# Both feed-forwards of a layer take x times the norm's weights, and the reciprocal root is multiplied in behind the products

## The chip, the core and the metric

The kernel runs on one core of a Trainium2 chip. The core has a matrix engine (TensorE, PE in the profile, with its weight loads as PEld), a vector engine (VectorE, DVE), an activation engine (ScalarE, ACT), GpSimd (POOL) and SyncE (SP). Here SP and POOL only issue transfers for most of the time. The engines run their own queues and meet at semaphores. The metric is the device time of one execution in microseconds; lower is better.

## The reference

Two layers (`DEPTH` = 2) work on 288 tokens: 256 of a prompt and 4 each of 8 samples. x has 1024 features. What matters here is the beginning and the end of a layer:

```
h = rmsnorm(x, lp['ffn1_norm'])
x = x + 0.5 * swiglu(h, lp['ffn1_wg'], lp['ffn1_wu'], lp['ffn1_wd'])
h = rmsnorm(x, lp['mix_norm'])
u = h @ lp['w_in']
...
x = x + merged @ lp['w_out']
h = rmsnorm(x, lp['ffn2_norm'])
x = x + 0.5 * swiglu(h, lp['ffn2_wg'], lp['ffn2_wu'], lp['ffn2_wd'])
gate = jax.nn.sigmoid(rmsnorm(x, lp['ple_norm']) @ lp['ple_gate'])
x = x + gate * (p.astype(x.dtype) @ lp['ple_proj'])
```

`rmsnorm(x, w)` is x times w divided by the root of the mean square over a token's 1024 features. `swiglu(h, wg, wu, wd)` is (silu(h wg) times h wu) wd, with 2816 hidden features. Between mix norm and `w_out` lie a recurrent mixer, a short convolution and a sparse attention over cached keys; the change does not touch them but for where their parameters lie.

## The kernel before

All activations lie with features on the 128 partitions and the 288 tokens along the row: x is eight *columns* `x[:, i, :]` of 128 x 288 (`DC` = 8). A product is 128 x 128 weights times one column, and a *tile* is one bank of PSUM, 128 output features of 288 tokens.

Weights come as *slabs* of 128 x 2048 through a ring of five (`ring`), loaded by SP in a fixed order, `NSLAB` = 117 a layer. A slab is freed (`slab_used`) when TensorE has used it. Most products are made with three passes in a rounded format (`dense3`): a slab is *split* into a rounded half (`slab_r`, three places, written by ScalarE in `split`) and the rest (written into the ring by VectorE in its own `split`), and so is every activation: `h_r` is the rounded half of `h` by ScalarE, and `rest` (line 1615) subtracts it on VectorE to leave the low half. The products are rounded x rounded, rounded x low, low x rounded. So a slab's use of two tiles is 2 x 8 x 3 = 48 products.

PSUM's eight banks are two rings of four: `ringA`, whose tiles ScalarE frees, and `ringV`, whose tiles VectorE frees.

A norm goes so: ScalarE squares the columns, TensorE multiplies them with a matrix of ones (`norm`, eight products in full fp32) so that each partition has the sum, VectorE makes mean plus epsilon (line 1618), ScalarE takes the root (1222), VectorE the reciprocal (1622), then column by column VectorE makes x times weight times reciprocal root (1626), ScalarE rounds (1228), VectorE subtracts (1615) and TensorE starts.

A feed-forward (`ffn`) then has eleven pairs of slabs: the first of a pair gives two tiles of the gate (ring A), the second two tiles of the up projection (ring V). Its first pair is made column by column, four tiles at once, as columns of `h` come: 8 columns x 4 tiles x 3 = 96 products, called the first block below. ScalarE takes SiLU from a gate tile in PSUM into `hid` (1236), VectorE multiplies by the other tile (1637), rounds (1639) and subtracts (1615), then both engines split two slabs. Twelve slabs of the down projection follow, and VectorE adds to x (1648), after which ScalarE squares the columns for the next norm.

Ahead of the second feed-forward stands the loop over x: TensorE makes the tiles of `w_out`, VectorE adds them to x (2150), ScalarE squares (into `ob`, `oc`), one slab is split for every two columns. Ahead of the next layer stands the gate loop: ScalarE takes a sigmoid from a tile (1570), VectorE multiplies by the embedding (2160) and adds to x (2162), again one slab for two columns. Each engine's order is the order of its code. At a layer's start VectorE waits for all five small parameter transfers of POOL (`params_in`, line 477; the norms' weights are in `prm`, the last transfer is `scv`).

Of the kernel before, what the change touches and what calls it, by code (L numbers as in the profile page):

```python
# [30 lines left out]
ALU = mybir.AluOpType  # L31
# [4 lines left out]
P = 128  # L36
# [103 lines left out]
class Lane:  # L140
# [20 lines left out]

    def own(self):

        name, n = self.last
        return self.sems(name), n
# [17 lines left out]
def build(nc, io, marks, found):  # L183
    ctx = ExitStack()
    with ctx:
# [28 lines left out]
        prm = sb("prm", P, NPARAM)  # L214
# [76 lines left out]
        assert c.at <= kv_at and d.at <= kv_at  # L291
        kvring = Carve(kv_at)(4, 1024)
# [137 lines left out]
        def _(eng):  # L430
            sp = Lane(eng, sems, marks, found)
            for dst, src in ((x[:, :, :], io["x"]), (cst[:, 0:4 * P], io["const"][:, 0:4 * P])):
                eng.dma_start(dst, src).then_inc(*sp.up("inputs_in", 16))
            eng.dma_start(pages[:, :], io["pages"]).then_inc(*sp.up("pages_in", 16))
# [8 lines left out]
            def body(L):  # L443

                slabs(L, 0, 4)
# [19 lines left out]
        def _(eng):  # L465
# [4 lines left out]
            def body(L):  # L470
                eng.wait_ge(*po.own())
                eng.wait_ge(*po.after("layer_ready"))
                for dst, src in ((prm[:, :], io["prm"]), (ptk[:, :, :].rearrange("p a t -> p (a t)"), io["p"]),
# [29 lines left out]
        def _(eng):  # L503
            pe = Lane(eng, sems, marks, found)
            state = {"slab": 0, "split": 0, "A": 0, "V": 0, "last": None}
            eng.wait_ge(*pe.next("inputs_in", 32))
# [49 lines left out]
            def dense3(s, nk, cols, j, src, kind, k0=0, start=True, stop=True, out=None, at=0, ready=None, m=P, only=None):  # L556
# [4 lines left out]
                x_r, x_b = as_r(src[0][:, :, :]), as_r(src[1][:, :, :])  # L561
                for kk_ in range(nk) if only is None else (only,):
# [3 lines left out]
                    mm(ps[0:m, 0:T], w_r[:, kk_, c_], x_r[:, k0 + kk_, :], start=start and kk_ in (0, only), stop=False)  # L566
                    mm(ps[0:m, 0:T], w_r[:, kk_, c_], x_b[:, k0 + kk_, :], start=False, stop=False)
                    mm(ps[0:m, 0:T], w_b[:, kk_, c_], x_r[:, k0 + kk_, :], start=False, stop=stop and kk_ in (nk - 1, only))
                return ps

            def norm(at=sq):
                ps = use("V")
                for i in range(DC):
                    eng.wait_ge(*pe.after("squares"))
                    mm(ps[:, 0:T], C("ones"), at[:, i, :] if at is sq else at[i // 4][:, i % 4, :], start=i == 0, stop=i == DC - 1)
                last().then_inc(*pe.up("bankV_full"))

            def ffn(at=sq):
                norm(at)
                tiles = []  # L580
                for kind in "AV":
                    s = slab3()
                    tiles += [(kind, use(kind), s, i) for i in range(2)]
                for kk_ in range(DC):
                    eng.wait_ge(*pe.after("h_ready"))
                    for kind, ps, s, i in tiles:
                        dense3(s, DC, 256, i, (h_r, h), kind, start=kk_ == 0, stop=kk_ == DC - 1, out=ps, only=kk_)
                        if kk_ == DC - 1:
                            last().then_inc(*pe.up(f"bank{kind}_full"))
# [1718 lines left out]
```

## Time and profile before

| | |
|---|---|
| median of 3 runs | 2405.37 us (2404.85 to 2406.77) |
| the profiled execution | 2404.79 us, its span 2403.1 us |
| TensorE | busy 2174.5 us |
| VectorE | busy 1331.5 us |
| ScalarE | busy 832.7 us |
| mean granted clock of TensorE | 0.934 |

The page gives busy times and the costliest groups of instructions. The timeline gives instructions with their start and length, and in square brackets how long the engine stood still before one and what released it. Windows give an engine's work and the granted clock within a stretch. All times are counted from the span's start.

### The profile page before, as it was taken

The page shows a single profiled execution, that of the slowest core. Times are in us where ns is not written, and L with a number is a line of the kernel's source. Part 1 is how long each engine was busy: PE and PEld are TensorE (multiplying, and loading weights), DVE is VectorE, ACT ScalarE, POOL GpSimd, SP SyncE. Part 2 cuts the span into 40 slices and gives each one's busy share as a digit, 9 for nine tenths or more (in the row PEclk, how much of TensorE's full clock was granted, in tenths as well). Part 3 has the DMA queues.
Part 4 walks back from the last instruction along what each step waited for, and adds up shares of the span by engine and source line. Part 5 has one row for each costly group of instructions (what it writes and reads, how often), then busy time and mean ns, then how long its engine had stood idle before and what let it go on. Part 6 is the DMA issues. An engine that isn't in the chain of part 4 may idle for free. (4 is left out here: it accounts for less than half of the span.)

```text
span 2403.1 us, 38183 instructions
## 1 busy us (share of the span) xinstructions
PE 2174.5 (90%) x15176; PEld 1898.6 (79%) x15176; DVE 1331.5 (55%) x1994; ACT 832.7 (35%) x1161; POOL 243.7 (10%) x414
## 2 busy tenths in 40 slices
PE   5999888789999698999989999868899978989998
PEld 5999886325687698999989999843257858989998
DVE  3554466795543656454655544667854435555545
ACT  3333433224120444333433334333232214443333
POOL 1000002453100000000010000035441000000000
PEclk9999998899995899999999999988899958999999
DMA  5445333375400244444444454324663002435452
GB/s 216 169 172 177 135 129 95 92 228 163 173 19 3 106 176 157 158 166 171 158 146 169 172 175 141 123 87 114 180 201 135 19 21 106 181 140 189 158 178 88
DMA packets 118676, 335.50 MB, mean 140 GB/s; under 512 B 18050, under 2 KB 75523, under 8 KB 87907
## 3 DMA queue, kind: packets, MB, share of 16 engines
q1 hardware_dynamic: 97618, 286.21, 34.3%
q0 software_dynamic: 17312, 41.78, 5.8%
q10 hardware_dynamic: 3568, 5.07, 0.6%
q8 instruction: 121, 1.98, 0.3%
q14 instruction: 57, 0.46, 0.1%
HBM read 327.93 MB, written 5.07 MB: 139 GB/s over the span
## 5 line engine op out<-in xcount | busy, mean ns | idle before, releaser
L516 PE MATMUL bank<-arena_r 128*128 128x288 f32 x4176 | 1116.0, 299 | 74.7 <-DVE h_r L1615 41.3
L516 PE MATMUL bank<-arena_r,ring_r 128*128 128x288 f32 (+1 forms) x3472 | 1029.8, 297 | 0.0
L516 PEld LDWEIGHTS bank<-arena_r 128*128 128x128 f32 x4176 | 753.0, 190 | 83.4 <-DVE h_r L1615 47.6
L516 PE MATMUL bank<-h_r,arena_r 128*128 128x288 f32 (+1 forms) x2448 | 731.2, 299 | 0.0
L1610 DVE TENSOR_TENSOR ring_r<-ring,arena_r 128x2048 fp32r<-128x2048 f32 x228 | 516.6, 2289 | 315.0 <-ACT arena_r L1212 292.5
L516 PEld LDWEIGHTS bank<-arena_r,ring_r 128*128 128x128 f32 (+1 forms) x3472 | 661.9, 191 | 0.0
L1212 ACT ACTIVATE arena_r<-ring 128x2048 fp32r<-128x2048 f32 x228 | 433.4, 1912 | 364.0 <-PE bank L516 350.0
L516 PEld LDWEIGHTS bank<-h_r,arena_r 128*128 128x128 f32 (+1 forms) x2448 | 468.3, 191 | 0.9
L516 PE MATMUL bank<-arena 128*128 128x128 f32 (+14 forms) x2472 | 339.8, 335 | 80.8 <-DVE arena L1741 20.8
L516 PEld LDWEIGHTS bank<-arena 128*128 128x128 f32 (+8 forms) x2472 | 234.4, 186 | 172.9 <-issue 49.2
L1637 DVE TENSOR_TENSOR arena<-bank,arena 128x288 f32<-128x288 f32 x88 | 40.2, 457 | 268.3 <-PE bank L516 227.8
L516 PE MATMUL bank<-ring,arena 128*32 128x256 f32 (+1 forms) x704 | 177.2, 438 | 11.9 <-DMA ring<-in_k 6.2
L516 PEld LDWEIGHTS bank<-ring,arena 128*32 128x32 f32 x704 | 71.4, 109 | 110.4 <-issue 29.7
L417 POOL DMA_DIRECT2D ring<-in_k x96 | 68.5, 713 | 705.2 <-issue 358.3
L1236 ACT ACTIVATE arena<-bank 128x288 f32<-128x288 f32 x88 | 36.0, 410 | 185.9 <-PE bank L516 185.9
L417 POOL DMA_DIRECT2D ring<-in_v x128 | 69.1, 540 | 132.3 <-PE bank L519 49.1
L399 POOL DMA_DIRECT2D arena<-in_ki x128 | 67.8, 529 | 114.7 <-issue 62.0
L516 PE MATMUL bank<-tmp,cst 128*128 128x288 f32 (+3 forms) x172 | 42.2, 472 | 35.3 <-ACT tmp L1217 20.6
L516 PEld LDWEIGHTS bank<-tmp,cst 128*128 128x128 f32 (+3 forms) x172 | 26.6, 199 | 46.0 <-issue 21.9
L1464 ACT ACTIVATE arena<-bank 128x512 f32<-128x512 f32 x56 | 32.4, 596 | 75.4 <-PE bank L516 64.7
L516 PE MATMUL bank<-h,ring 128*128 128x288 f32 x192 | 57.7, 460 | 0.0
L516 PEld LDWEIGHTS bank<-h,ring 128*128 128x128 f32 x192 | 40.6, 217 | 20.7 <-issue 8.9
(290 smaller groups left out, 1674.1 us busy)
## 6 DMA issues: line engine op xcount, KB each, us to landing
ring<-in_w SPq DMA_DIRECT2D x234, 1024.0 KB, 4.9
ring<-in_v POOLq DMA_DIRECT2D x128, 128.0 KB, 3.1
ring<-in_v SPq DMA_DIRECT2D x128, 128.0 KB, 2.9
ring<-in_k SPq DMA_DIRECT2D x96, 128.0 KB, 3.7
ring<-in_k POOLq DMA_DIRECT2D x96, 128.0 KB, 3.6
arena<-in_ki POOLq DMA_DIRECT2D x128, 32.0 KB, 2.0
arena<-in_ki SPq DMA_DIRECT2D x128, 32.0 KB, 2.0
arena<-in_k SPq DMA_DIRECT2D x32, 128.0 KB, 3.5
```

The lines of the kernel that those rows point to most:

```text
L399: eng.dma_start(kiring[half(odd), slot, PAGE * p:PAGE * (p + 1)], one(io["ki"][bass.ds(at, 1)])).then_inc(*ln.up(f"{who}_kiblock_in{slot}" ...
L417: eng.dma_start(dst, src).then_inc(*ln.up(f"{who}_kvblock_in{home_of[n]}", 16))
L516: state["last"] = nc.tensor.matmul(out, lhsT, rhs, start=start, stop=stop, skip_group_check=True)
L1212: a(as_r(slab_r[:, m_ % ROUNDED, :]), ring[:, SPLIT[m_] % SLOTS, :], ACT.Copy).then_inc(*ac.up("act_step"))
L1236: a(hid[:, j, :], ps[:, 0:T], ACT.Silu).then_inc(*ac.up("bankA_free"))
L1464: a(nm[hh][name][:, :, :].rearrange("p a b -> p (a b)"), take(), ACT.Copy).then_inc(*ac.up("bankA_free"))
L1610: tt(as_r(w_), w_, as_r(slab_r[:, m_ % ROUNDED, :]).bitcast(F32), ALU.subtract).then_inc(*ve.up("dve_step"))
L1637: tt(hid[:, j, :], take()[:, 0:T], hid[:, j, :], ALU.mult).then_inc(*ve.up("bankV_free"))
```

## The change

The reciprocal root is one number a token, so it can be multiplied in behind a product over the features. Now the columns that both feed-forwards take are x times the norm's weights (`feed`, VectorE), rounded (`round_chunk`, ScalarE) and split (`low`, VectorE) as soon as each column of x is finished. TensorE makes the products of columns 0 to 5 for the first block's four tiles, then the eight products with ones, then columns 6 and 7. VectorE multiplies the gate tile by `rstd` out of PSUM, ScalarE takes SiLU in place, VectorE multiplies by `rstd` once more (for the up projection's part) and then by the other tile. VectorE thus frees the gate's banks of ring A. `prm` holds both layers' parameters and is loaded at the start behind x; the ones and the page table come behind slab 0; VectorE waits for the other parameters only behind the first feed-forward. At the program's start the roundings of columns and slabs are interleaved. The mix norm and the last norm (`ple`) are as before.

TensorE:

```diff
+            def draw():
+
+                ps = use("A")
+                drawn.append((ps, 4 + state["A"]))
+                return ps
+
+            def ffn(name, L):
+                low, rounded = fed[name]
+                sums = draw()
                 tiles = []
...
                 for kind in "AV":
                     s = slab3()
-                    tiles += [(kind, use(kind), s, i) for i in range(2)]
-                for kk_ in range(DC):
+                    tiles += [(kind, draw() if kind == "A" else use("V"), s, i) for i in range(2)]
+                    for kk_ in range(DC - 2):
+                        if kind == "A":
+                            eng.wait_ge(*pe.after("h_ready"))
+                        chunk(kk_, tiles[-2:])
+                if name == "ffn1" and L == 0:
+                    eng.wait_ge(*pe.next("ones_in", 16))
+                for i in range(DC):
+                    eng.wait_ge(*pe.after("squares"))
+                    mm(sums[:, 0:T], C("ones"), (ob, oc)[i // 4][:, i % 4, :], start=i == 0, stop=i == DC - 1)
+                last().then_inc(*pe.up("bankA_full"))
+                pe.mark("sum_full")
+                for kk_ in (DC - 2, DC - 1):
                     eng.wait_ge(*pe.after("h_ready"))
```

VectorE:

```diff
+            def feed(i, L_, name):
+
+                eng.wait_ge(*ve.own())
+                ts(fed[name][0][i], x[:, i, :], par(L_, name, i), None, ALU.mult).then_inc(*ve.up("dve_step"))
+                ve.mark("h_chunk")
+
+            def low(i, name):
+
+                eng.wait_ge(*ve.after("h_rounded"))
+                rest(fed[name][0][i], fed[name][1][i])
+                ve.mark("h_ready")
...
+            def ffn():
+                eng.wait_ge(*ve.after("sum_full"))
+                inverse_root(drawn_bank(), "bankA_free")
+                for j2 in range(0, FC, 2):
+                    for j in (j2, j2 + 1):
+                        eng.wait_ge(*ve.after("gate_full"))
+                        tt(hid[:, j, :], drawn_bank()[:, 0:T], rstd[:, :], ALU.mult).then_inc(*ve.up("bankA_free"))
+                        ve.mark("scaled")
+                    for j in (j2, j2 + 1):
+                        eng.wait_ge(*ve.after("silu"))
+                        tt(hid[:, j, :], hid[:, j, :], rstd[:, :], ALU.mult).then_inc(*ve.up("dve_step"))
...
                 for j in range(DC):
                     tt(x[:, j, :], take()[:, 0:T], x[:, j, :], ALU.add).then_inc(*ve.up("bankV_free"))
                     ve.mark("x_ready")
+                    feed(j, L, "ffn2")
+                    if j:
+                        low(j - 1, "ffn2")
+                    if j == DC - 1:
+                        low(j, "ffn2")
                     if j % 2:
                         split(1)
```

ScalarE:

```diff
+            def feed(i, name):
+                round_chunk(i, name)
+                square(i, (ob, oc))
...
                 for j in range(4):
-                    square(2 * j, (ob, oc))
-                    square(2 * j + 1, (ob, oc))
+                    feed(2 * j, "ffn2")
+                    feed(2 * j + 1, "ffn2")
                     split(1)
-                norm()
                 ffn()
...
                         ac.mark("gate_ready")
+                        if L + 1 < DEPTH and 2 * cp + j:
+                            feed(2 * cp + j - 1, "ffn1")
                     split(1)
+                if L + 1 < DEPTH:
+                    feed(DC - 1, "ffn1")
```

What this does to the order of instructions is shown at three places. On TensorE at layer 0's second feed-forward, before, the products with ones stand right behind the last of `w_out` (`tmp_r` is the merged branches' low half) and ahead of every product with `h`:

```order
L516 MATMUL bank<-arena_r 128x288
L516 MATMUL bank<-tmp_r,arena_r 128x288
L516 MATMUL bank<-arena_r,ring_r 128x288
L516 MATMUL bank<-ob,cst 128x288 x4
L516 MATMUL bank<-oc,cst 128x288 x4
L516 MATMUL bank<-arena_r 128x288
L516 MATMUL bank<-h_r,arena_r 128x288
L516 MATMUL bank<-arena_r,ring_r 128x288
```

Now they stand behind 72 products of the first block and ahead of the last 24:

```order
L528 MATMUL bank<-arena_r 128x288
L528 MATMUL bank<-h_r,arena_r 128x288
L528 MATMUL bank<-arena_r,ring_r 128x288
L528 MATMUL bank<-ob,cst 128x288 x4
L528 MATMUL bank<-oc,cst 128x288 x4
L528 MATMUL bank<-arena_r 128x288
L528 MATMUL bank<-h_r,arena_r 128x288
L528 MATMUL bank<-arena_r,ring_r 128x288
```

On VectorE in the loop over x ahead of it, before, two additions (`x<-bank,x`) and one slab (`ring_r`) alternate, then comes the norm:

```order
L2150 TENSOR_TENSOR x<-bank,x 128x288 x2
L1610 TENSOR_TENSOR ring_r<-ring,arena_r 128x2048
L1618 TENSOR_SCALAR rstd<-bank 128x288
L1622 RECIPROCAL rstd<-rstd 128x288
L1626 SCALAR_TENSOR_TENSOR h<-x,prm,rstd 128x288 x3
L1615 TENSOR_TENSOR h_r<-h,arena_r 128x288
```

Now each addition has its column's scaling (line 1687) and the subtraction of the column before (line 1675) behind it:

```order
L2247 TENSOR_TENSOR x<-bank,x 128x288
L1687 TENSOR_SCALAR h<-x,prm 128x288
L1675 TENSOR_TENSOR h_r<-h,arena_r 128x288
L2247 TENSOR_TENSOR x<-bank,x 128x288
L1687 TENSOR_SCALAR h<-x,prm 128x288
L1675 TENSOR_TENSOR h_r<-h,arena_r 128x288
L1670 TENSOR_TENSOR ring_r<-ring,arena_r 128x2048
```

The norm's scaling moved from behind the root into this loop. On VectorE inside a feed-forward, before, a pair of tiles is two times three operations on `hid` (it lies in `arena`) and two slabs:

```order
L1637 TENSOR_TENSOR arena<-bank,arena 128x288
L1639 CAST arena_r<-arena 128x288
L1615 TENSOR_TENSOR arena_r<-arena,arena_r 128x288
L1637 TENSOR_TENSOR arena<-bank,arena 128x288
L1639 CAST arena_r<-arena 128x288
L1615 TENSOR_TENSOR arena_r<-arena,arena_r 128x288
L1610 TENSOR_TENSOR ring_r<-ring,arena_r 128x2048 x2
```

Now four operations with `rstd` stand ahead of them:

```order
L1721 TENSOR_TENSOR arena<-bank,rstd 128x288 x2
L1725 TENSOR_TENSOR arena<-arena,rstd 128x288 x2
L1728 TENSOR_TENSOR arena<-bank,arena 128x288
L1730 CAST arena_r<-arena 128x288
L1675 TENSOR_TENSOR arena_r<-arena,arena_r 128x288
L1728 TENSOR_TENSOR arena<-bank,arena 128x288
L1730 CAST arena_r<-arena 128x288
L1675 TENSOR_TENSOR arena_r<-arena,arena_r 128x288
L1670 TENSOR_TENSOR ring_r<-ring,arena_r 128x2048 x2
```

## Rows read from the trace of the kernel before

**Rows 1.** The page's first part: busy time, share of the span, instructions
```profile
PE 2174.5 (90%) x15176; PEld 1898.6 (79%) x15176; DVE 1331.5 (55%) x1994; ACT 832.7 (35%) x1161; POOL 243.7 (10%) x414
```

**Rows 2.** Waits of TensorE: total us, times, longest us
```profile
PE bank L516 <- DVE h_r L1615: 41.3, 6, 9.9
```

**Rows 3.** Timeline of PE at layer 0's second feed-forward: start, duration, instructions
```profile
944.75 2.10 PE L516 MATMUL bank<-ob,cst 128*128 128x288 f32 x8
946.69 2.10 PE L516 MATMUL bank<-oc,cst 128*128 128x288 f32 x8
954.84 0.58 PE L516 MATMUL bank<-arena_r 128*128 128x288 f32 x1 [6.04 <-DVE h_r L1615]
```

**Rows 4.** Windows of PE behind that gap: length, busy, granted clock, DMA
```profile
954.84:959.40 4.56, 4.56 (x19) 0.50 0.00 0
959.40:969.70 10.30, 10.30 (x79) 1.00 0.01 2
```

**Rows 5.** Timeline of PE at the turn from layer 0 to layer 1
```profile
1205.65 0.29 PE L516 MATMUL bank<-arena_r,ring_r 128*128 128x288 f32 x1
1208.72 1.78 PE L516 MATMUL bank<-tmp,cst 128*128 128x288 f32 x3 [2.78 <-ACT tmp L1217]
1221.66 0.58 PE L516 MATMUL bank<-arena_r 128*128 128x288 f32 x1 [7.18 <-DVE h_r L1615]
```

**Rows 6.** Timeline of PE at layer 1's second feed-forward
```profile
2135.42 2.10 PE L516 MATMUL bank<-ob,cst 128*128 128x288 f32 x8
2145.50 0.58 PE L516 MATMUL bank<-arena_r 128*128 128x288 f32 x1 [6.04 <-DVE h_r L1615]
```

**Rows 7.** Start of the program: PE, ACT and DVE timeline, DMA issue of x
```profile
17.82 5.58 PE L516 MATMUL bank<-tmp,cst 128*128 128x288 f32 x16 [17.82 <-ACT tmp L1217]
33.33 0.58 PE L516 MATMUL bank<-arena_r 128*128 128x288 f32 x1 [9.93 <-DVE h_r L1615]
...
9.39 1.28 ACT L1212 ACT_TABLE_LOAD   x1 [9.39 <-DMA ring<-in_w]
15.43 1.91 ACT L1212 ACTIVATE arena_r<-ring 128x2048 fp32r<-128x2048 f32 x1 [1.04 <-DMA ring<-in_w]
...
21.80 6.69 DVE L1610 TENSOR_TENSOR ring_r<-ring,arena_r 128x2048 fp32r<-128x2048 f32 x3 [21.80 <-DMA scv<-in_scv]
...
x<-in_x SPq DMA_DIRECT2D x1, 1152.0 KB, 5.3
```

**Rows 8.** DVE timeline, the root's chain at layer 0's second feed-forward
```profile
949.93 0.45 DVE L1618 TENSOR_SCALAR rstd<-bank 128x288 f32<-128x288 f32 x1
952.95 1.38 DVE L1626 SCALAR_TENSOR_TENSOR h<-x,prm,rstd 128x288 f32<-128x288 f32 x3
```

**Rows 9.** DVE and ACT timeline, x's columns ahead of that feed-forward
```profile
927.83 0.81 DVE L2150 TENSOR_TENSOR x<-bank,x 128x288 f32<-128x288 f32 x2
933.17 0.82 DVE L2150 TENSOR_TENSOR x<-bank,x 128x288 f32<-128x288 f32 x2
...
929.03 1.90 ACT L1212 ACTIVATE arena_r<-ring 128x2048 fp32r<-128x2048 f32 x1
```

**Rows 10.** DVE and ACT timeline inside a feed-forward, pair after pair
```profile
112.42 0.46 DVE L1637 TENSOR_TENSOR arena<-bank,arena 128x288 f32<-128x288 f32 x1 [1.90 <-PE bank L516]
113.63 4.49 DVE L1610 TENSOR_TENSOR ring_r<-ring,arena_r 128x2048 fp32r<-128x2048 f32 x2
...
115.55 0.41 ACT L1236 ACTIVATE arena<-bank 128x288 f32<-128x288 f32 x1 [1.28 <-PE bank L516]
118.75 0.41 ACT L1236 ACTIVATE arena<-bank 128x288 f32<-128x288 f32 x1 [2.79 <-PE bank L516]
```

**Rows 11.** Groups of instructions: busy us, mean ns of one, idle before
```profile
L1637 DVE TENSOR_TENSOR arena<-bank,arena 128x288 f32<-128x288 f32 x88 | 40.2, 457 | 268.3 <-PE bank L516 227.8 <-ACT arena L1236 40.6
L1925 DVE TENSOR_SCALAR tmp<-arena,prm 128x288 f32<-128x288 f32 x8 | 2.4, 363 | 6.2 <-ACT arena L1433 6.2
...
L1228 ACT ACTIVATE arena_r<-h 128x288 fp32r<-128x288 f32 x64 | 28.3, 445 | 30.6 <-DVE h L1626 30.6
```

More of the change, by code:

```diff
@@ L291, in build @@
         assert c.at <= kv_at and d.at <= kv_at
+        columns = lambda ap: [ap[:, i, :] for i in range(ap.shape[1])]
+        early_r = arena[:, kv_at + 2048:kv_at + 2048 + 4 * T].rearrange("p (c t) -> p c t", t=T)
+        fed = {"ffn1": (columns(sq), columns(oa) + columns(early_r)), "ffn2": (columns(h), columns(h_r))}
+        drawn = []
         kvring = Carve(kv_at)(4, 1024)
@@ new lines, in ffn, with chunk @@
+            def ffn(name, L):
+                low, rounded = fed[name]
+                sums = draw()
+                tiles = []
+                def chunk(kk_, which):
+                    for kind, ps, s, i in which:
+                        dense3(s, DC, 256, i, (rounded, low), kind, start=kk_ == 0, stop=kk_ == DC - 1, out=ps, only=kk_)
+                        if kk_ == DC - 1:
+                            last().then_inc(*pe.up(f"bank{kind}_full"))
+                            if kind == "A":
+                                pe.mark("gate_full")
@@ L585, in ffn @@
+                for i in range(DC):
[4 more added lines that the diff above has]
+                for kk_ in (DC - 2, DC - 1):
                     eng.wait_ge(*pe.after("h_ready"))
[L586 to L589, printed above, removed]
+                    chunk(kk_, tiles)
@@ L1223, in norm @@
                 ac.mark("root")
+            def norm(embedded=None):
+                root()
                 if embedded:
@@ L1623, in norm @@
                 eng.wait_ge(*ve.own())
+            def norm(gain, rounded=True):
+                inverse_root(take(), "bankV_free")
                 for i in range(DC + 2):
@@ L1653, in body @@
                 ve.mark("layer_ready")
-                eng.wait_ge(*ve.next("params_in", 80))
-                state["merging"] = False
+                state["merging"], state["layer"] = False, L
                 if L == 0:
-                    split(ROUNDED)
-                ffn("ffn1")
-                ve.mark("ffn1_done")
+                    for i in range(DC):
+                        feed(i, L, "ffn1")
+                    split(1)
+                    for i in range(DC - 2):
+                        low(i, "ffn1")
+                    split(1)
+                    for i in (DC - 2, DC - 1):
+                        low(i, "ffn1")
+                    split(1)
+                ffn()
+                eng.wait_ge(*ve.next("params_in", 64))
                 norm("mix")
```

117 lines of the change are left out of this document (71 added, 46 removed).

## The prediction

> **What bounds the kernel now.** The page comes first: TensorE is busy 90% of the span, VectorE 55%, ScalarE 35% [rows 1]. A change pays where TensorE stands still, or where it works at half clock. The view of waits names the largest cause: products that wait for `h_r` of line 1615, the low halves of the normalised x, 41.3 us in six waits [rows 2]. The timeline of TensorE places them. At layer 0's second feed-forward the sum of squares (two groups of four products with ones, 944.75 and 946.69, so 3.88 us for eight) is followed by 6.04 us of nothing, and the first product with `h` starts at 954.84 [rows 3]. The clock has fallen by then: the next 4.56 us hold 19 products at granted clock 0.50 (1.2 GHz), after that it is 1.00 (2.4 GHz) [rows 4]. Layer 1's second feed-forward has the same gap of 6.04 [rows 6]. At the turn between the layers TensorE waits 2.78 for the squares, then 7.18 for `h` [rows 5]. At the program's start the first product with `h` comes at 33.33 [rows 7]. The other two of the six waits are those of the mix norm, which the change leaves alone.
>
> A tile of 24 products fills in 3.2 us at full clock (115.55 to 118.75 [rows 10]), 0.133 us each. The first block of a feed-forward (four tiles, 96 products) takes 12.8 at full clock; behind the gap it takes 4.56 for 19 of them and 77 × 0.133 = 10.27 for the rest, 14.83.
>
> **The change, site by site.** Each feed-forward entry now needs no root to begin: columns are scaled by the weights alone, and 72 of the 96 products stand ahead of the eight products with ones, 24 behind. Without any wait an entry is 12.8 + 3.88 = 16.68.
>
> *Layer 0, second.* Before: 944.75 to 954.84 + 14.83 = 969.67, 24.92 us. What is late now? Ahead of it VectorE and ScalarE take two columns of x and one slab in 5.34 (927.83 to 933.17), ScalarE's rounding of the slab starting 1.20 behind the first addition (929.03) [rows 9]. Now VectorE adds (0.46), scales (0.36, the row of an operation with the same operands, L1925), subtracts (0.46), adds and scales, which with overlaps is some 2.05 us; ScalarE rounds and squares (0.445 and about the same) before it turns to the slab [rows 11]. The slab's rounding starts at about 2.8 in place of 1.2, a pair takes 6.9 (the first 6.55, it has one subtraction less), and the fourth begins at 927.83 + 6.55 + 13.8 = 948.2, not at once when its products are there at 944.9. Column 5's low half is in that pair's first 1.3 us: 949.5. TensorE wants it five times six products behind 944.75, at 948.75. I charge 0.8 us of wait; columns 6 and 7 are there by 951, and wanted much later. The second slab's split ends at 948.2, wanted at 949.6. So 16.68 + 0.8 = 17.5, a gain of 7.4. Bounds: no stall (8.2), or a pair 1 us longer than counted (4.4).
>
> The Trainium skill, page "VectorE: DVE Perf Modes", section "Mode 2×_2P — use both read ports for one tensor", says that an fp32 operation with a scalar and its source in SBUF runs at two elements a cycle, while one with two tensors cannot. The rows agree in direction (363 against 457 ns [rows 11]); by the two-tensor price each pair would be 0.2 longer, and the gain here 0.6 less.
>
> *Layer 1, second.* The same rows at 2135.42 and 2145.50 [rows 6]: gain 7.4.
>
> *Turn of the layers.* Before: from the end of the gate products (1205.65 + 0.13 = 1205.78) to 1221.66 + 14.83 = 1236.49, 30.7 us; this holds both waits, products with ones at a low clock, and the wait of VectorE for the parameters. Now the weights of both layers are there from the start and the columns of layer 1 follow the gate loop, where TensorE fills a tile every 3.2. Per pair VectorE has two times (0.46 × 3 + 0.36), and the slab's 2.2: 5.7 of 6.4. ScalarE has 2 × 1.3 and 1.9. Both keep up; column 5's low half is due about 1206.7, wanted at 1209.8; the last square by 1210, wanted at 1215.4. So 16.68, a gain of 14.0. Bounds: 11 (3 us lost on a late column) to 14.
>
> *Start.* Before: 33.33 + 14.83 = 48.16. VectorE stood until 21.80 for the parameters, the last of them scv; slab 0 was there by 9.39, slab 2 by 15.43 [rows 7]. Now VectorE waits for x (5.3 us to landing [rows 7], issued in the first microsecond) and 89 KB of weights behind it: I take 7.0, between 6.3 and 9.4, when the slab behind them had landed. From there: first column scaled 7.4; ScalarE's table load (1.28) 8.7; four roundings at a pace of 0.37, 10.2; slab 0 rounded (1.9) 12.1; split 14.35; first low half, and TensorE starts at 14.85. The second slab is split by 18.8, wanted at 21.7. At 1.2 GHz for 4.56 as behind the other gaps, then 10.27 and 3.88: 33.6. Gain 14.6, bounds 12.2 and 15.3.
>
> *Inside every feed-forward.* For two tiles VectorE gets four more operations with `rstd`, 4 × 0.457 = 1.83 us [rows 11]. Now it spends two times 1.21 on the products and 4.4 on two splits [rows 10], 6.8 of the 12.8 that TensorE takes; with the addition 8.7. That it is nothing rests on the deadlines: V's second tile is full at 12.8 from the pair's start, both products are done at 14.1, the next V slab is split by 16.3, and wanted at 12.8 + 6.4 = 19.2. The next A tiles, full at 16.0 and 19.2, are scaled at 18.5 and 19.3; their banks are wanted at 25.6. Margin on the V slab 2.9 us. If it were gone, each of the 40 repeats would cost what it is late.
>
> *Behind the sum, at each entry.* Let the sum end at s. The chain from reading it to the finished reciprocal is 3.02 (949.93 to 952.95 [rows 8]); scaling, SiLU and the multiplication bring it to s + 4.9; two product triples 7.35; the V slab's split 9.6. TensorE has 24 products (3.2) and two A tiles (6.4) until then, also 9.6. I charge 0.1 each, 0.4 in all, bounds 0 and 4 × 1.
>
> The Trainium skill, "ScalarE: Activation LUTs", "Table sets: the hidden batching unit", gives about 2.7 us for a switch of table set, and SiLU's load now stands between root and first SiLU. The trace has 1.28 for a load [rows 7], which fits beneath the reciprocal; at 2.7 the first SiLU would come 0.1 later at each entry.
>
> **Sum.** 14.6 + 7.4 + 14.0 + 7.4 − 0.4 = 43.0. The profiled execution took 2404.79 us (span 2403.1), 0.6 under the median of 2405.37: 2404.79 − 43.0 = 2361.8, and I say 2362. The half clock behind the three later gaps is in it (2.03 each): the rows show it behind waits of 6 us and more.
>
> **Rivals.**
> 1. *The entries close only in part.* The x loop ahead of the second feed-forwards falls behind by more (7.9 us a pair: 3.8 of stall, 3 less at each of the two), and weights land at 9.4 (2.4 less), the V slab is 1 us late at each entry (3.6 less). Together 12: 2374; half of it 2368. For it: the x loop is already longer than TensorE's 6.4 by my count. Against: four V banks let TensorE run ahead. Chance 0.15 for over 2369.
> 2. *Slower: the V slab is late in each pair.* VectorE does its work in order; where a scaling waits for a tile that fills late, the splits queue behind it and TensorE waits for `ring_r`. Above the margin of 2.9 us each further 1.08 us eats the whole 43. At 2 us late it is 2362 + 80 = 2442. For it: 22 more exchanges with ScalarE per feed-forward. Against: VectorE idles 6 of 12.8 us. Chance 0.05.
> 3. *Gained, then waited for.* The attention stages wait on cache transfers; if these ran by their own time, 43 us earlier would mean 43 more of waiting: 2405. Against: the weight queue, and the cache blocks behind it, are released by TensorE's use of slabs, and shift with it. Chance 0.04.
> 4. *More comes back*, as the clock falls less often elsewhere, and the start is at 6.3: 2350 to 2355. The page "TensorE: Matmul & The Clock Gate" of the Trainium skill, section "What's actually happening", says that the default is the lower clock and activity releases it; by the row above the dip follows the gap. Chance 0.06.
>
> **Numbers.** My forecast, all four gaps closed within about 1 us, is 2355 to 2369 and has 0.70. With the near part of rivals 1 and 4 the range is 2354 to 2376. A difference of 0.2% (4.8 us) is about what a measurement tells from none. Faster 0.91 (forecast, rivals 1 and 4), within it 0.04 (rival 3), slower 0.05 (rival 2).
>
> **What the changed profile would show.** TensorE's waits for line 1675's `h_r` at feed-forwards: none over 1 us; two of 6 us left for the mix norm. First block's end near 33.6; granted clock 1.00 throughout the three later entries. `ones` products in one run of 3.9 us with 24 products behind. VectorE busy some 75 us more (176 × 0.457, less 32 × 0.15 where a scaling takes the place of an operation with two tensors). A wait of TensorE for `ring_r` in the middle of a feed-forward would prove me wrong by rival 2, one in its first block by rival 1.

## The result, and the profile after

The changed kernel takes **2352.82 us** (median of four runs, 2348.41 to 2353.65), the kernel before 2405.36: a ratio of 0.9777, interval 0.976 to 0.9794. That is 52.5 us less where 43.0 was forecast, and 1.2 below the low end of the range. The profiled execution took 2348.41.

Here are the page's first line and the view of TensorE's waits. Before, TensorE was busy 90% of the span and VectorE 1331.5 us [rows 1], and TensorE waited 41.3 us in six waits for `h_r` [rows 2]:

```profile
PE 2154.6 (92%) x15176; PEld 1878.0 (80%) x15176; DVE 1402.1 (60%) x2170; ACT 832.8 (35%) x1161; POOL 242.5 (10%) x412
...
PE bank L528 <- DVE ring_r L1670: 34.6, 6, 16.1
PE bank L528 <- DVE tmp_r L1675: 14.4, 1, 14.4
PE bank L528 <- DVE h_r L1675: 13.4, 4, 6.0
```

VectorE works 70.6 us longer (75 forecast), and TensorE does not wait for that in the loops. Of `h_r`'s 13.4, two waits of 6.05 are the mix norm's. Of `ring_r`'s 34.6, 32.2 are two waits ahead of the attention's end, which the kernel before has too. TensorE's timeline shows the four entries:

```profile
14.44 0.58 PE L528 MATMUL bank<-oa_r,arena_r 128*128 128x288 f32 x1 [14.44 <-DVE tmp_r L1675]
25.77 2.10 PE L528 MATMUL bank<-ob,cst 128*128 128x288 f32 x8
39.59 0.40 PE L528 MATMUL bank<-oa_r,arena_r 128*128 128x288 f32 x1 [0.24 <-DVE ring_r L1670]
...
931.20 0.40 PE L528 MATMUL bank<-arena_r 128*128 128x288 f32 x1 [0.67 <-DVE h_r L1675]
938.82 2.10 PE L528 MATMUL bank<-oc,cst 128*128 128x288 f32 x8
950.70 0.40 PE L528 MATMUL bank<-arena_r 128*128 128x288 f32 x1 [0.28 <-DVE ring_r L1670]
...
1187.95 2.10 PE L528 MATMUL bank<-ob,cst 128*128 128x288 f32 x8
1203.11 0.41 PE L528 MATMUL bank<-oa_r,arena_r 128*128 128x288 f32 x1 [1.57 <-DVE ring_r L1670]
...
2093.41 0.40 PE L528 MATMUL bank<-arena_r 128*128 128x288 f32 x1 [0.66 <-DVE h_r L1675]
2112.92 0.40 PE L528 MATMUL bank<-arena_r 128*128 128x288 f32 x1 [0.29 <-DVE ring_r L1670]
```

The gaps of 6.04, 7.18 and 9.93 [rows 3, 5 to 7] are gone. What stands in their place is 0.67 for column 5 at both second feed-forwards, and 0.24, 0.28, 1.57 and 0.29 for the V slab behind the sums, 2.4 together. The first block now ends at 32.8 (48.16 before: 15.3 gained). From the end of the products ahead of it to its own end, layer 0's second feed-forward now takes 17.5 (24.9 before: 7.4), the turn 16.6 (30.6: 14.0), layer 1's second 17.5 (25.2: 7.7). These are 44.4; less the 2.4, the sites give 42.0. The granted clock at the three later entries is 1.00, where [rows 4] had 0.50:

```profile
926.00:944.00 18.00, 17.34 (x118) 1.00 0.18 59
1178.00:1196.00 18.00, 18.00 (x125) 1.00 0.37 125
2088.00:2106.00 18.00, 17.34 (x117) 1.00 0.17 59
```

The span fell by 56.4, from 2403.1 to 2346.7. So some 14 us of this execution's gain lie where the change moved no instruction. About 4 of them belong to this execution alone, which took 2348.41 where the median is 2352.82.

TensorE's windows say where most of the rest lies. Here are 120 us inside either layer's second feed-forward, first the kernel before, then the one after (length, busy with the records of products, granted clock, DMA share, GB/s). Both are busy throughout at granted clock 1.00:

```profile
980.00:1100.00 120.00, 120.00 (x902) 1.00 0.47 161
2170.00:2290.00 120.00, 120.00 (x902) 1.00 0.48 164
```

```profile
965.00:1085.00 120.00, 120.00 (x913) 1.00 0.48 167
2120.00:2240.00 120.00, 120.00 (x914) 1.00 0.48 167
```

The same products, at the same clock, come every 120/902 = 0.1330 us before and every 120/913 = 0.1314 after (a window also counts the products that its two ends cut; the distances from start to start are 133.3 and 131.7 ns here). Over the whole trace, the mean of the roughly 10,300 distances from one full-clock product of 288 columns to the next is 133.25 ns before and 132.25 after. At 1.0 ns each that is 10 us. It is spread over most stages with such products, and not over all: layer 1's stage ahead of its second feed-forward kept the old pace, where layer 0's has the new one. These are 60 us of either, in the kernel after; the kernel before has 453 in both:

```profile
830.00:890.00 60.00, 60.00 (x458) 1.00 0.47 176
1980.00:2040.00 60.00, 60.00 (x452) 1.00 0.51 193
```

### The profile page after: what moved, and what is told of

It reads as the page before. It is cut to its first block and busy times, and to the rows that moved or that the text cites. A ratio compares the mean times of both kernels' runs of the same rounds, so it can differ in the third digit from the quotient of the medians.

```text
span 2346.7 us, 38363 instructions
## 1 busy us (share of the span) xinstructions
PE 2154.6 (92%) x15176; PEld 1878.0 (80%) x15176; DVE 1402.1 (60%) x2170; ACT 832.8 (35%) x1161; POOL 242.5 (10%) x412
## 5 line engine op out<-in xcount | busy, mean ns | idle before, releaser
L528 PE MATMUL bank<-arena_r 128*128 128x288 f32 x3824 | 1002.1, 298 | 47.4 <-DVE ring_r L1670 32.7
L528 PE MATMUL bank<-arena_r,ring_r 128*128 128x288 f32 (+1 forms) x3120 | 924.0, 296 | 0.0
L528 PEld LDWEIGHTS bank<-arena_r,ring_r 128*128 128x128 f32 (+1 forms) x3120 | 590.3, 189 | 0.0
L528 PE MATMUL bank<-h_r,arena_r 128*128 128x288 f32 x1744 | 520.7, 299 | 0.0
L528 PEld LDWEIGHTS bank<-h_r,arena_r 128*128 128x128 f32 x1744 | 332.8, 191 | 0.8
L528 PE MATMUL bank<-tmp_r,arena_r 128*128 128x288 f32 x832 | 245.8, 295 | 0.0
L528 PEld LDWEIGHTS bank<-tmp_r,arena_r 128*128 128x128 f32 x832 | 157.1, 189 | 0.1
L528 PE MATMUL bank<-oa_r,arena_r 128*128 128x288 f32 x448 | 133.9, 299 | 16.3 <-DVE tmp_r L1675 14.4
L528 PE MATMUL bank<-oa_r,ring_r 128*128 128x288 f32 x384 | 114.8, 299 | 0.0
L528 PEld LDWEIGHTS bank<-oa_r,arena_r 128*128 128x128 f32 x448 | 85.3, 190 | 16.8 <-issue 14.4
```

The lines of the kernel that those rows point to most:

```text
L528: state["last"] = nc.tensor.matmul(out, lhsT, rhs, start=start, stop=stop, skip_group_check=True)
```

## The experiments

None of these kernels leaves out any of the computation. The labels that begin with b_ are the kernel before with an edit, those with a_ the kernel after. Sizes of `prm` are in words of 4 bytes per partition. The kernel before, run beside them, had medians of 2405.3 to 2406.6.

**Is it the addresses?** The change widens `prm` from 89 words to 178, and with it moves everything that lies behind it: `rstd` and, last, the arena, in which `h_r`, `hid_r` and the rounded slabs lie. Theory: the gain above the forecast comes from that move, not from the order of work. Rival: it comes from the changed work, as TensorE's and VectorE's instructions meet differently. b_wide is the kernel before with that move alone:

```
-        prm = sb("prm", P, NPARAM)
+        prm = sb("prm", P, 2 * NPARAM)[:, 0:NPARAM]
```

> The kernel before, with 89 unused words behind its parameters, so that all tensors behind them lie where the changed kernel has them; not one instruction differs. Theory (the address of the arena, in which h_r and slab_r lie, sets the pace of the products): the three-pass products start 132.2 ns apart on average in place of 133.25, and the time falls by about 10 us to 2395. Rival (the pace follows from the new order of work, or differs from execution to execution): pace 133.25, time 2405.

It took 2394.34 (2388.74 to 2395.33), ratio 0.9943 [0.9927, 0.996]: 11.7 us less with not one instruction changed. Its windows, 120 us inside the same two feed-forwards:

```profile
975.00:1095.00 120.00, 120.00 (x913) 1.00 0.48 167
2160.00:2280.00 120.00, 120.00 (x913) 1.00 0.48 167
```

a_exact is the reverse: the kernel after, with layer 1's parameters in a tensor of their own behind the arena, loaded by a transfer of their own, so that every other tensor begins at its old address.

```
-        prm = sb("prm", P, DEPTH * NPARAM)
+        prm = sb("prm", P, NPARAM)
...
-        LEFT = (nc.sbuf_bytes_remaining - 64) // 4
+        LEFT = (nc.sbuf_bytes_remaining - 64) // 4 - NPARAM
         arena = sb("arena", P, LEFT)
+        prm_1 = sb("prm_1", P, NPARAM)
```

> The changed kernel with layer 1's parameters in a tensor behind the arena, so that every tensor up to and with the arena has its old address. Theory (addresses alone give the pace): the three-pass products are 133.3 ns apart everywhere again, and the time is the forecast's, about 2362. Rival (order of work and addresses together): some stretches at 132 ns, 2353.

It took 2364.35 (2360.71 to 2368.18), ratio 0.9828 [0.9811, 0.9844], and its pace is nearly that of before (133.2 ns over the trace):

```profile
965.00:1085.00 120.00, 120.00 (x903) 1.00 0.48 166
2120.00:2240.00 120.00, 119.79 (x899) 1.00 0.50 174
```

This is the change without the move: 41.0 us less (37.5 to 45.5 by the interval), where the sum said 43.0 and the sites' rows 42.0. The two parts add up: 41.0 + 11.7 = 52.7, measured 52.5. The rival fell.

**Which address?** b_pad96 makes the kernel before's `prm` 96 words wider, b_align moves `cst`'s end by 4 words and `prm`'s by 11; a_unshift gives the kernel after 7 words more than it has, 96 in place of 89. I first thought that the place within 128 bytes counted, and that 96 words (three times 128 bytes) would bring the old pace back.

```
-        prm = sb("prm", P, NPARAM)
+        prm = sb("prm", P, NPARAM + 96)[:, 0:NPARAM]
```

> The changed kernel with 7 more unused words behind its parameters, so that the arena is moved by 96 words from where it was before, a multiple of 128 bytes. Theory (address): products 133.25 ns apart again, time about 10 us over the changed kernel, 2363, which is the forecast's own figure. Rival (order of work): 132.2 ns and 2353.

> The kernel before with 4 unused words behind the constants and 11 behind the parameters, so that ring, x, h and arena all begin at a multiple of 16 words from the first tensor. If alignment of the operands sets the pace, it is the best of all here: under 132 ns, time 2390 or less. If only the arena's residue that the change happened to give is good, 132.2 and 2395; if addresses do not matter, 133.25 and 2405.

> The kernel before with 96 unused words behind the parameters: all tensors behind them move by 384 bytes, as in the changed kernel with 7 words more. Theory (the old arrangement is slow by itself, and most shifts leave it): about 132 ns and 2394. Rival (only odd shifts matter, and the changed kernel gains pace otherwise): 133.25 and 2405.

That theory fell. a_unshift took 2348.9 (2345.93 to 2354.88), b_align 2394.07, b_pad96 2393.84 (ratio 0.9955 [0.9939, 0.9972]); each had 131.9 to 132.1 ns per product. b_arena then left `prm` alone and put 89 unused words directly ahead of the arena:

```
         pend = sb("pend", P, 4, 16)
+        sb("unused", P, NPARAM)
         LEFT = (nc.sbuf_bytes_remaining - 64) // 4
```

> The kernel before with 89 unused words directly ahead of the arena, behind all other tensors: only the arena (h_r, slab_r, the mixers' tiles) moves, and the parameters, rstd and the small tensors stay. Theory (the place of the arena against ring and h, which hold the other halves of weights and activations, sets the pace): as with 89 words behind the parameters, 132 ns and 2394. Rival (one of the small tensors does it): 133.25 and 2405.

2394.73 (2392.85 to 2395.09), ratio 0.9954 [0.9936, 0.9971]. So moving the arena is enough. What about the move does it: any displacement, a period longer than 128 bytes, or the parts counted from the arena's end? The same line with 1, 64 and 128 words, and a kernel with the arena's end alone moved (b_top), tell these apart:

> The kernel before with 1 unused word (4 bytes) directly ahead of the arena, nothing else. Theory A (any displacement of the arena against the tensors ahead of it ends the slow pace): about 132.0 ns per product and 2394, as 89, 96 and 11 words gave. Theory B (the pace goes by where the arena begins within a block of 128 bytes or more): a shift of 4 bytes changes little of that, 133.2 ns and 2405. Theory C (it is the place of the arena's end, where the key cache's blocks lie, counted against its front): one word is as nothing, 2405.

> The same with 64 unused words (256 bytes). Theory A: 132.0 ns, 2394. Theory B, if the block is 256 bytes or less: 133.2 ns and 2405, since the place within the block is the old one; if the block is 512 bytes or more: 2394. Theory C: between 2394 and 2405.

> The same with 128 unused words (512 bytes). Theory A: 132.0 ns, 2394. Theory B, for a block of 512 bytes or less: 133.2 ns and 2405. Theory C: 2394, as with 89 words.

> The kernel before with every tensor at its old address, the arena alone 89 words shorter, so that what is counted from its end (the caches' blocks and the ring for keys) lies 89 words nearer to its front. Theories A and B: 133.2 ns and 2405, since h_r, hid_r and the rounded slabs have not moved. Theory C: 132.0 ns and 2394.

| kernel before, with | arena moved by | median us | ratio, interval | mean ns per product |
|---|---|---|---|---|
| b_ar1 | 4 bytes | 2394.21 | 0.9949 [0.9932, 0.9965] | 132.10 |
| b_arena | 356 bytes | 2394.73 | 0.9954 [0.9936, 0.9971] | 132.02 |
| b_pad96 (by `prm`) | 384 bytes | 2393.84 | 0.9955 [0.9939, 0.9972] | 132.09 |
| b_ar64 | 256 bytes | 2406.55 | 1.0002 [0.9993, 1.0012] | 133.24 |
| b_ar128 | 512 bytes | 2407.51 | 1.0 [0.9991, 1.001] | 133.25 |
| b_top | 0, end alone | 2405.89 | 1.0 [0.999, 1.001] | 133.23 |

One word gives the whole gain, 256 or 512 bytes give nothing: what counts is the arena's place within 256 bytes, theory B of the expectations above, with a block of 256. (With a block of 128 bytes the 384 of b_pad96 would have kept the old pace.) The windows of b_ar1, then of b_ar64:

```profile
975.00:1095.00 120.00, 120.00 (x909) 1.00 0.48 166
2160.00:2280.00 120.00, 120.00 (x910) 1.00 0.49 167
```

```profile
980.00:1100.00 120.00, 120.00 (x902) 1.00 0.47 162
2170.00:2290.00 120.00, 120.00 (x902) 1.00 0.48 164
```

**By itself, or against the other tensors?** b_all1 has its one unused word ahead of `cst`, the first tensor, so all move alike. a_block is the kernel after with the arena two whole blocks from its old place (`prm` 128 words wider in place of 89).

> The kernel before with one unused word (4 bytes) ahead of every tensor, so that all have moved alike. If the place within 256 bytes counts by itself (absolute): 132.1 ns and 2394, as with one word ahead of the arena alone. If it is the arena's place against the tensors ahead of it (x, ring, tmp) that counts: 133.2 ns and 2405.

> The kernel after with prm 128 words wider than before in place of 89, so that the arena begins two whole blocks of 256 bytes behind its old place. If the pace goes by the arena's place within 256 bytes, as the shifts by 1, 64 and 128 words said for the kernel before, this one too has 133.2 ns per product, and takes what a_exact took: 2361 to 2368. If it is something else that the change did: 132.2 ns and 2353.

b_all1: 2406.32 (2403.79 to 2407.76), ratio 1.0 [0.999, 1.0009], 133.25 ns. So the arena's own place is nothing; its distance from the tensors ahead of it counts. a_block: 2356.68 (2351.91 to 2358.34), ratio 0.9789 [0.9771, 0.9806], below the 2361 to 2368 that I expected. Its windows, early in the first feed-forward and in layer 1's second:

```profile
100.00:170.00 70.00, 70.00 (x532) 1.00 0.48 168
2120.00:2240.00 120.00, 120.00 (x900) 1.00 0.48 167
```

The late stage has the old pace (0.1333), the first one the new (0.1316; a_exact has 528 records there, 0.1326). Its mean is 132.98, between the two, and so is its time. At the turn the same holds for layer 1's first feed-forward: the new pace while it makes gate and up products, the old one in its down projection:

```profile
1240.00:1300.00 60.00, 60.00 (x457) 1.00 0.54 194
1340.00:1370.00 30.00, 30.00 (x227) 1.00 0.53 178
```

These gate and up products are the ones for which the change moved an operand: their columns are now read from `tmp_r`, `oa_r` and `arena_r`, where they were `h_r` and `arena_r`. All other stages of a_block have the old pace. So the period of 256 bytes holds for the kernel before in each of its runs, and in the changed kernel wherever the operands are still the old ones. For the first feed-forwards it does not: in a_block the arena and the small tensors ahead of it lie 512 bytes further on than in a_exact, and these products come every 131.9 to 132.0 ns in place of 133.0 to 133.1.

**Is the pace of a shifted kernel fixed?** No. The five kernels whose arena keeps its old distance within 256 bytes (the kernel before, b_ar64, b_ar128, b_top, b_all1) have 133.0 to 133.4 ns in every stage of their traces where such products run back to back. In shifted ones a stage can have 130.0, 131.7, 132.2 or 132.8, and can also fall back to 133.3. Here are 60 us of layer 0's stage ahead of the second feed-forward, first in b_arena, then in a_five (an experiment below), which has the addresses of the kernel after and 453 records where that has 458:

```profile
830.00:890.00 60.00, 60.00 (x463) 1.00 0.49 178
```

```profile
830.00:890.00 60.00, 60.00 (x453) 1.00 0.49 184
```

So the arrangement decides whether the faster paces can occur. What decides in which stage and which execution they do is not shown.

**Does the early parameters' part stand alone?** b_params is the kernel before with the weights of both layers loaded first, and only the late parameters waited for later; it has the wider `prm` too.

```
+            for dst, src in ((x[:, :, :], io["x"]), (prm[:, :].rearrange("p (l n) -> p l n", l=DEPTH), io["prm"].rearrange("l p n -> p l n"))):
...
                 ffn("ffn1")
                 ve.mark("ffn1_done")
+                eng.wait_ge(*ve.next("params_in", 64))
```

> The kernel before with the change's loading alone: both layers' parameters behind x, ones and page table behind slab 0, the wait for the other parameters behind the first feed-forward. The norm still stands ahead of the products. By the forecast's terms: the start gains what VectorE stood for the parameters (first product with h near 28 in place of 33.3, 5 us), the turn 2 us; with the pace of the shifted arrangement (10 us) 2388. If the loading were most of the change's 52 us, under 2365.

2385.76 (2380.05 to 2392.23), ratio 0.9919 [0.9895, 0.9942]. Against b_pad96, which has the move alone, that is 8.1 us less. Its waits for `h_r`, and its timeline at the start and at the turn:

```profile
PE bank L520 <- DVE h_r L1619: 34.1, 6, 6.0
...
29.70 0.58 PE L520 MATMUL bank<-arena_r 128*128 128x288 f32 x1 [4.96 <-DVE h_r L1619]
...
1211.98 0.58 PE L520 MATMUL bank<-arena_r 128*128 128x288 f32 x1 [4.95 <-DVE h_r L1619]
```

The wait falls from 9.93 to 4.96 at the start and from 7.18 to 4.95 at the turn [rows 5, 7]. The start does not gain all of that, as the products with ones last 6.97 there in place of 5.58 [rows 7]: the first product with `h` comes at 29.70, not at 33.33 and not at the 28 that I expected. By the ends of the first blocks the start gains 3.9 (44.30 for 48.16) and the turn 2.8 (27.8 for 30.6 from the last gate product): 6.7 of the 8.1. The root's chain, nearly 5 us, stays at both. So loading early takes some 7 or 8 us of the 41. By subtraction, doing without the root ahead of the products takes the rest.

**What does it bring that the products with ones stand late?** a_sumfirst puts them back at the head of each feed-forward.

```
                 sums = draw()
+                for i in range(DC):
+                    eng.wait_ge(*pe.after("squares"))
+                    mm(sums[:, 0:T], C("ones"), (ob, oc)[i // 4][:, i % 4, :], start=i == 0, stop=i == DC - 1)
```

> The changed kernel with the products with ones at the head of each feed-forward, ahead of all 96 products of its first block; columns are fed as in the change. Theory (TensorE needs the 72 products ahead of the ones to cover the last columns' squares): TensorE waits for squares at the second feed-forwards (last square about 6 us behind the end of w_out, less 3.9 of ones: 2 to 3 us each), 1 at the turn, 3 to 4 at the start: 8 to 10 us slower than the change, 2362. Rival (the weights-only columns are all of the gain, the place of the ones none): 2353.

2359.48 (2359.45 to 2360.27), ratio 0.9811 [0.9793, 0.9828]: 6.7 more than the kernel after, less than the 8 to 10 expected. TensorE waits for squares now:

```profile
PE bank L528 <- ACT ob L1255: 15.2, 1, 15.2
...
933.98 2.46 PE L528 MATMUL bank<-oc,cst 128*128 128x288 f32 x4 [2.13 <-ACT oc L1255]
...
2099.92 0.75 PE L528 MATMUL bank<-oc,cst 128*128 128x288 f32 x2 [2.15 <-ACT oc L1255]
```

The small waits for `h_r` and `ring_r` are gone in exchange (3.7 us). But 3.4 us at half clock follow each of the two waits of over 2 us, which the kernel after does not have. Most of the gain needs only that the products with `h` don't wait for the root; their order against the ones is worth a sixth of it.

**The small waits left.** a_five leaves columns 5 to 7, in place of 6 and 7, for behind the sum.

```
-                    for kk_ in range(DC - 2):
+                    for kk_ in range(DC - 3):
...
-                for kk_ in (DC - 2, DC - 1):
+                for kk_ in (DC - 3, DC - 2, DC - 1):
```

> The changed kernel with columns 0 to 4 ahead of the products with ones and 5 to 7 behind them. Theory (the 0.67 us waits for column 5 ahead of the second feed-forwards, and the waits of 0.24, 0.28, 1.57 and 0.29 for the second V slab behind the first block, are one thing: too little work where it is wanted): both kinds go, since 12 more products stand behind the sum, 3.7 us less than the changed kernel, 2349. Rival (waits move on to the ones, as squares or slabs are late): no gain, 2353.

Both kinds of small wait are gone; only the two old ones of `ring_r` and the mix norm's two are left:

```profile
PE bank L528 <- DVE ring_r L1670: 32.2, 2, 16.1
PE bank L528 <- DVE h_r L1675: 12.1, 2, 6.0
```

It took 2349.26 (2346.21 to 2351.98), ratio 0.976 [0.9743, 0.9776], 3.6 less than the kernel after, but the intervals overlap. The waits removed are 3.7. That these two agree proves little, as the pace of some stages differs between the two traces too.

a_load and a_five_nop look at the 1.57 at the turn. In the kernel after, ScalarE's load of the root's table does not begin until the sum has been read, though ScalarE has been idle for 10 us:

```profile
1192.57 1.28 ACT L1269 ACT_TABLE_LOAD   x1 [10.20 <-DVE rstd L1697]
1193.86 0.45 ACT L1269 ACTIVATE rstd<-rstd 128x288 f32<-128x288 f32 x1
...
1194.41 1.95 DVE L1701 RECIPROCAL rstd<-rstd 128x288 f32<-128x288 f32 x1 [1.92 <-ACT rstd L1269]
```

a_load moves ScalarE's wait for the freed gate ahead of its last column; a_five_nop is a_five with an empty instruction behind that wait.

```
+                eng.wait_ge(*ac.after("gate_free", 2))
                 if L + 1 < DEPTH:
                     feed(DC - 1, "ffn1")
-                eng.wait_ge(*ac.after("gate_free", 2))
```

> The changed kernel with ScalarE's wait for the gate ahead of its last column at the turn of the layers, so that only one wait stands ahead of the root. Theory (the root's table load was held by that wait): the root starts 0.5 us behind VectorE's mean at the turn and not 1.8, and TensorE's wait of 1.57 us for the second V slab there falls to 0.3. Rival: the load stays behind the sum, 1.57 stays.

> The changed kernel with columns 5 to 7 behind the ones, and an empty instruction of ScalarE between the wait for the gate and the root at the turn of the layers. Theory (at the turn the load of the root's table waits behind the sum, 1.3 us, because a second wait stands ahead of it): the root starts 0.6 us behind the sum there as at the other entries, no wait of TensorE for ring_r of over 0.3 us at any entry. Time 2349 or below. Rival: the load stays behind the sum, nothing changes there.

In a_load the load no longer stands behind the sum, and VectorE waits 0.58 for the root where it waited 1.92; on ScalarE, VectorE and TensorE:

```profile
1193.57 0.44 ACT L1269 ACTIVATE rstd<-rstd 128x288 f32<-128x288 f32 x1 [8.88 <-DVE rstd L1697]
...
1194.12 1.95 DVE L1701 RECIPROCAL rstd<-rstd 128x288 f32<-128x288 f32 x1 [0.58 <-ACT rstd L1269]
...
1202.81 0.40 PE L528 MATMUL bank<-oa_r,arena_r 128*128 128x288 f32 x1 [0.22 <-DVE ring_r L1670]
```

The wait of 1.57 became 0.22. The whole, 2353.71 (two runs), cannot show 1.3 us. In a_five_nop the empty instruction changed nothing in that chain (the load still begins behind the sum, at 1190.40); it took 2347.52 (2345.9 to 2349.5), ratio 0.9757 [0.974, 0.9773]. Of all versions a_five_nop, a_unshift (2348.9) and a_five have the lowest medians, 3.6 to 5.3 us below the kernel after, about what can be told from nothing.

**Rival 2 with the margin used up.** a_extra10 puts ten dependent operations of VectorE, 4.89 us, ahead of the two splits in nine pairs of each feed-forward.

```
+                    if j2 < FC - 4:
+                        for _ in range(10):
+                            eng.wait_ge(*ve.own())
+                            tt(gate[:, 0, :], rstd[:, :], rstd[:, :], ALU.mult).then_inc(*ve.up("dve_step"))
                     split(2)
```

> The changed kernel with ten more dependent VectorE operations (rstd times rstd into a tile unused there) ahead of the two slabs of each of the first nine pairs of a feed-forward, 0.49 us each, 4.9 in all. Theory (a V slab has 2.8 us to spare): each following V slab is 2.1 us late, 36 times, 2353 + 76 = 2429, with waits of TensorE for ring_r inside the feed-forwards. Rival (VectorE idles 3.6 us a pair, so the margin is larger or the delay is made up): under 2375.

2509.06 (two runs), ratio 1.0431 [1.0409, 1.0454]: 156 us more than the kernel after, twice what 2.1 us of lateness in 36 pairs would give. Its waits, one of its waits in TensorE's timeline, and the windows around it:

```profile
PE bank L528 <- DVE ring_r L1670: 126.2, 38, 16.1
...
995.70 0.61 PE L528 MATMUL bank<-arena_r 128*128 128x288 f32 x1 [5.21 <-DVE ring_r L1670]
...
982.00:988.00 6.00, 6.00 (x48) 1.00 0.49 168
988.00:994.00 6.00, 2.49 (x19) 0.97 0.83 321
994.00:1000.00 6.00, 4.30 (x18) 0.50 0.09 38
1000.00:1006.00 6.00, 6.00 (x45) 0.96 0.13 19
```

36 waits take 94 us, 2.6 each. Behind them TensorE goes on at half clock: in the whole trace it is at half clock for 422 us, in the kernel after for 272. At half speed, TensorE does in 150 us what takes 75 at full speed, so these cost 75. 94 + 75 = 169, where the two profiled executions differ by 163. Rival 2's mechanism is real, and its point is passed with 4.9 us more work per pair. A late microsecond costs 156/94, 1.7 times what I gave.

## Why the prediction was wrong

**What failed: "A tile of 24 products fills in 3.2 us at full clock ..., 0.133 us each".** The row was right for the kernel before, and the sum took it over: it moved, added and removed instructions, and let the pace of the 10,000 that nothing touches stand. But the change also makes `prm` wider, and so moves the arena by 356 bytes against the tensors ahead of it. That alone is worth 11 to 12 us (b_wide, b_arena, and the distance from a_exact to the measured time). The sum put this term at nothing, without a reason. No bound or rival of mine held it either. Rival 4 gave 2350 to 2355 as a time, and the measured time falls into it, but by luck. It named the clock and an earlier start. The start gave 0.7 beyond the sum. Outside the four entries TensorE was at half clock for 283 us in the trace before and for 270 after; but it was for 269 in a_exact too, which took 2364. The forecast of 43.0 itself fits a_exact's 41.0 within its interval, and its terms miss by little: the entries' blocks gain 1.0 more than forecast and the waits behind the sums cost 2.0 more.

**Site by site**, the forecasts against the rows:

- Start: 14.6 forecast, 15.3 measured. The weights let VectorE begin at 6.61, not 7.0; TensorE began at 14.44, not 14.85. The first block ends at 32.8 (forecast 33.6).
- Layer 0's and layer 1's second feed-forward: 7.4 each forecast, measured 7.4 and 7.7. Before the change, layer 1's block took 15.1 behind its gap and not the 14.8 of the forecast. Column 5 was late by 0.67 and 0.66 (forecast 0.8).
- Turn: 14.0 forecast and 14.0 measured within the block.
- Behind the sum: 0.4 forecast, 2.4 measured, of it 1.57 at the turn. The root's table load was the piece left out: I counted the root's chain from [rows 8], where the load is done before the sum comes. At the turn it stands behind the wait for it. By the Trainium skill, page "ScalarE: Activation LUTs", section "Table sets: the hidden batching unit", a switch of table set costs about 2.7 us; the row has 1.28, as in [rows 7], and the root follows at once, so the row decides.
- Inside the loops: nothing forecast. VectorE's additions for the two tiles of a pair start 3.16 apart, and the V slab keeps some 2.8 us of margin (2.9 forecast); no wait for `ring_r` stands in a loop. In VectorE's timeline the additions and the splits read so, as in [rows 10]:

```profile
992.16 0.46 DVE L1728 TENSOR_TENSOR arena<-bank,arena 128x288 f32<-128x288 f32 x1 [1.80 <-PE bank L528]
995.32 0.46 DVE L1728 TENSOR_TENSOR arena<-bank,arena 128x288 f32<-128x288 f32 x1 [1.86 <-PE bank L528]
996.53 4.49 DVE L1670 TENSOR_TENSOR ring_r<-ring,arena_r 128x2048 fp32r<-128x2048 f32 x2
```

- Half clock: the dips behind the three later gaps are gone, as the windows in the section on the result show.

Rival 1 (entries close in part) did not come: the sites lost 2.4 behind the sums and 1.3 at column 5, 3.7 in all, where the forecast had 2.0 and the rival 12 more. Rival 2 did not come; a_extra10 shows where it would. Rival 3 (gained, then waited for) fell with a_exact, which keeps 41.0 of the sites' 42.0.

**What stays open.** It is not shown why the distance of the arena from the other tensors, taken within 256 bytes, changes the pace by 1.0 to 1.2 ns in 133. Which pair of operands it is (the weights `arena_r` and `ring_r`, or the moving `tmp_r`, `h_r` and `arena_r`) was not tried. Nor does the distance explain all. In the kernel after, the same kind of products has 131.7 ns in layer 0's stage at 830 and 133.3 in layer 1's at 1980, with nothing moved between. In a_block the first feed-forwards have a pace of their own. The small tensors that `prm` moves besides the arena were not looked at one by one; b_arena shows only that they are not needed.

## What to carry to other kernels

A multiplier that is common to a row of the output can be put behind the products, and then the sum it needs may be taken late; here its gain, 41 us by a_exact with 4 us of uncertainty, could be forecast at 43 from gaps, the queue of the helping engines and one deadline per slab. A change that makes a tensor larger also moves those behind it: before reading a difference of half a per cent as the change's, run the old kernel with the same padding (b_wide), and try one word of padding in any kernel whose products run back to back. Where a root and another function alternate, look at which wait the table load stands behind.

## What the runs showed of the hardware

- Products of 288 columns with a weight load each come every 133.2 ns or every 131.9 to 132.1 ns (means over a trace of the kernel before and its shifted forms) by where their operands lie against each other in SBUF. Shifts of 256 and 512 bytes leave the pace, 4, 356 and 384 bytes change it, and it is 11 to 12 us of 2405. By stage the shifted forms have 130.0 (463 records in 60 us), 131.7 (458) or 133.3 (453) ns. The Trainium skill, page "SBUF — State Buffer", section "🔬 SBUF: two separate sides", says that TensorE never waits for anyone at its port. These runs show only TensorE's pace changing with addresses, and not who is waited for; but its pace is not independent of where the operands lie.
- A wait for late operands can cost TensorE more than its length: 94 us of waits in a_extra10 brought 150 us more at half clock, and two waits of 2.1 us in a_sumfirst brought 3.4 us each, while none of the waits of up to 1.57 us at the entries of the kernel after brought any.
- A table load of ScalarE took 1.28 us, and stands ahead of the function's operation but may be behind a wait that the function has.
